# Running an expert's accumulation matmuls ahead of, instead of behind, the next mixer step on TensorE

### Which function is being tuned?

```python
h = modulate(rms_norm(x, g_norm1), shift1, scale1)
proj = h @ w_in
mixed = concat([pool_mixer(a, ...), spatial_gating(u, v, ...)])
x = x + gate1 * (mixed @ w_out)
h = modulate(rms_norm(x, g_norm2), shift2, scale2)
...                                    # top-k of scores: idx, gate
u_e = expert_down[idx]                 # 128 rows of 1024 for each token
v_e = expert_up[idx]
act = gelu(einsum('thkd,td->thk', u_e, h))
x = x + gate2 * einsum('thk,thkd->td', gate * act, v_e)
return rms_norm(x, g_final)
```

### What was edited?

In TensorE's loop over the slots, the call of `add_expert` moves ahead of the mixer steps of the same slot. Nothing is changed on another engine, and no wait, buffer or operation is added or removed. Beyond slot 265 there are no mixer steps, so the stream is the same there.

```diff
             for x in TABLE:
+                add_expert(x)
                 for tile, n in mixer_steps(x.g):
                     mixer(n, tile)
-                add_expert(x)
                 for what, at in WIDE_AT.items():
                     if x.g == at and what[0] == "copy":
                         spread_h2(*what[1:])
```

### What did one profiled run look like?

The page is one execution under the profiler, slowest core; times in us unless marked ns, Lnnn a source line. Parts: engine busy times, 40 slices in busy tenths (PEclk is TensorE's granted clock), DMA queues, the critical chain, the costliest instruction groups (busy, mean ns, idle before and its releaser), DMA issues.

```text
span 2855.6 us, 37916 instructions
## 1 busy us (share of the span) xinstructions
PE 1962.8 (69%) x12940; PEld 898.9 (31%) x12940; DVE 1917.2 (67%) x4729; ACT 1210.1 (42%) x3860; POOL 1121.9 (39%) x1032
## 2 busy tenths in 40 slices
PE   5798898877976676665666767665666666666554
PEld 4454453443542332231322323231322322232110
DVE  5876676775767466677676756677676866676554
ACT  1245454464453344444344444444344544444333
POOL 0033333444434244444444444444444444444332
PEclk9897898888977567665766656565666657565555
DMA  9799999999999999999999999999999999999997
GB/s 404 284 370 397 399 419 403 402 420 412 419 408 398 419 420 421 421 421 421 420 421 420 417 416 413 422 421 421 421 406 421 418 421 405 422 421 421 421 421 311
DMA packets 170230, 1166.39 MB, mean 408 GB/s; under 512 B 19123, under 2 KB 25779, under 8 KB 36790
## 3 DMA queue, kind: packets, MB, share of 16 engines
q0 software_dynamic: 147456, 1073.81, 91.2%
q1 hardware_dynamic: 22582, 90.17, 8.0%
HBM read 1156.03 MB, written 7.86 MB: 408 GB/s over the span
## 4 chain that ended last, share of the span: by engine, by line
DMA 53%; PE 22%; DVE 13%; ACT 6%; issue 3%; SPq 2%; POOL 0%; DVEq 0%; POOLq 0%; ACTq 0%
DMA work<-experts,expert_rows 41%; DMA weights<-experts,expert_rows 8%; PE ps_sum L803 7%; DVE work L1418 6%; PE ps_small L769 4%; PE ps_m L711 3%; DMA work<-w_ada 2%; PE ps_wide L743 2%; PE ps_m L655 2%; PE ps_m L666 1%; ACT weight L1008 1%; ACT diag L1013 1%; DMA vn_u<-x_scratch 1%; SPq L569 1%; PE ps_m L675 1%
## 5 line engine op out<-in xcount | busy, mean ns | idle before, releaser
L607 POOL DMA_INDIRECT work<-experts,expert_rows x930 | 1022.0, 1099 | 1559.6 <-PE ps_sum L803 1393.6
L1418 DVE CUSTOM_DVE_ANT_0 work<-work 128x1024 f32<-128x1024 f32 x930 | 1135.6, 1222 | 727.9 <-DMA work<-experts,expert_rows 726.4
L803 PE MATMUL ps_sum<-work,diag 128*32 128x256 f32 x7440 | 826.1, 529 | 724.7 <-ACT diag L1013 722.5
L1006 ACT ACTIVATE act_out<-act_in 128x1 f32<-128x1 f32 x1024 | 207.5, 203 | 1177.6 <-DVE act_in L1418 1174.3
L803 PEld LDWEIGHTS ps_sum<-work,diag 128*32 128x32 f32 x7440 | 171.6, 127 | 1266.5 <-ACT diag L1013 1189.8
L1013 ACT ACTIVATE diag<-const,weight 128x32 f32<-128x32 f32 x1024 | 329.1, 321 | 33.5
L1008 ACT ACTIVATE weight<-gate,act_out 128x1 f32<-128x1 f32 x1024 | 301.6, 295 | 33.2
L769 PE MATMUL ps_small<-h_t,weights 128*128 128x128 f32 x1344 | 300.6, 393 | 0.0
L769 PEld LDWEIGHTS ps_small<-h_t,weights 128*128 128x128 f32 x1344 | 257.8, 286 | 132.4 <-issue 126.3
L743 PE MATMUL ps_wide<-h_cur,const 32*128 32x512 f32 x260 | 205.9, 882 | 0.8 <-ACT work L979 0.8
L803 PE MATMUL ps_sum<-weights,diag 128*32 128x256 f32 x752 | 89.4, 563 | 107.0 <-ACT diag L1013 99.3
(11 more groups left out here) (175 smaller groups left out, 1674.6 us busy)
## 6 DMA issues: line engine op xcount, KB each, us to landing
work<-sides SPq DMA_DIRECT2D x44, 576.0 KB, 8.4
work<-w_ada SPq DMA_DIRECT2D x12, 2048.0 KB, 23.5
work<-experts,expert_rows POOLq DMA_INDIRECT x930, 15.7
weights<-sides SPq DMA_DIRECT2D x16, 576.0 KB, 37.6
weights<-w_in SPq DMA_DIRECT2D x3, 2048.0 KB, 17.1
x_buf<-x SPq DMA_DIRECT2D x8, 512.0 KB, 11.4
weights<-w_out SPq DMA_DIRECT2D x2, 2048.0 KB, 35.7
x_scratch<-h_buf SPq DMA_DIRECT2D x7, 512.0 KB, 8.2
```

Of the source, the lines that this page charges most:

```text
L607: nc.gpsimd.indirect_dma_start(ring[x.ring], None, experts, bass.IndirectOffsetOnAxis(ap=rows_flat[:, x.column:x.column + 1], axis=0),).th ...
L803: last = nc.tensor.matmul(ps_sum[quarter(c), x.group, :], diag[:, x.ring, :], ring[x.ring][:, D + c * QCOLS:D + (c + 1) * QCOLS], start=x. ...
L1006: nc.scalar.activation(act_out[:, s:s + 1], act_in[:, s:s + 1], ACT.Gelu).then_inc(s_gelu, 1)
L1418: nc.vector.tensor_tensor_reduce(down, down, h2_spread[x.segment % 2], 1.0, 0.0, ALU.mult, ALU.add, act_in[:, x.g % TURN:x.g % TURN + 1]). ...
```

### What were the times without the change?

| | |
|---|---|
| time, median of 3 runs | 2857.36 us (2851.7 to 2863.17) |
| the profiled execution: its time, its span | 2857.36 us, 2855.6 us |
| busy share of the span: PE, DVE, ACT, POOL | 69%, 67%, 42%, 39% |
| HBM traffic | 1156.03 MB read, 408 GB/s over the span |
| chain that ended last: DMA, PE, DVE, ACT | 53%, 22%, 13%, 6% |
| granted clock, mean share of full | 0.699 |

### Did it help?

New time over old: 1.0076, so slower.

The change made the kernel slower: 2879.51 us (median of 6 runs, 2872.1 to 2883.05) against 2856.85 us (median of 6 runs, 2851.7 to 2863.17), a ratio of 1.0076 with a 95% interval of 1.0064 to 1.0087. The profiled execution has a span of 2880.8 us, 25.2 us more than before.

The account below looks back on a forecast made before the run. The prediction took the expert gathers to set the pace in slots 0 to 265. It summed 2857 us, less 1 for buffers freed sooner, plus 2 for TensorE's idling at copies, to 2858 us, range 2843 to 2874 us.

Parts of the forecast that it names:

- Nothing is added, the mixer only moves one slot later against the adds: TensorE between two expert adds: still one mixer step and a slot's other parts, only the mixer step is the one before.
- the sum: Whole kernel: 2857 - 1 + 2 = 2858 us, from buffers freed sooner and TensorE's idling at copies of h_t.
- The DMA share is 1.01, so waits behind it are hidden: Slots 0 to 265: gathers set the pace, share 1.01 from 500 to 600 us; TensorE's and VectorE's waits lie behind them.
- TensorE idles 1.5 us more at each copy of h_t, at most 21 us, of which 2 us show: Projection behind ScalarE's copy: now follows an add needing the next diagonal; two copies, 7 tiles, at most 21 us, 2 taken.
- A buffer comes free one mixer step sooner, once: 0 to 2 us: Ring of gather buffers: one comes free up to about 2 us sooner, once and not per slot; gain 0 to 2 us.
- The way to the other side: From 140 to 900 us: earlier adds win back the dip from 421 to 407 GB/s, up to 25 us, about 2835 us; chance 0.12.

### Why was the prediction wrong?

**The main cause.** The change moved TensorE's mixer steps one slot later, and VectorE, which reads their results at fixed slots of its own in-order stream, did not move. VectorE stalled in front of its mixer steps, and with it the dot products of the next slots. VectorE's three waits for mixer results (at its window sums, its statistics of v and its residual) rose from 17.5 to 51.5 us in all from 150 to 1000 us, the DMA fell from 409 to 388 GB/s between 290 and 700 us, and the time rose by 0.76%, 22.7 us. Two opposite moves show that it is mostly the distance from TensorE's step to VectorE's reader. The changed kernel with VectorE's mixer steps one slot later as well dropped to 1.0034 of the kernel before (1.0023 to 1.0044). The old kernel, TensorE untouched, with VectorE's mixer steps one slot sooner rose to 1.0093 (1.0076 to 1.0109), with VectorE's waits for ScalarE's roots up from 6.0 to 21.6 us too.

How the stalls reach the gathers, which set the pace, is shown in sums and in part argued. A buffer of the 6-deep ring comes free when its slot has been through dot product, diagonal and add. From TensorE's add of slot 40 to that of slot 266, which took 641 us before and 667 us after, TensorE's waits for diagonals rose from 100.4 to 114.4 us and GpSimd's waits for a free buffer from 373.3 to 411.2 us. TensorE was also busy 12.4 us longer there, of which about 10 us are unexplained. After one stall of 6.83 us TensorE's next add waited 2.41 us for its diagonal; after another of 6.21 us the next add did not wait at all.

That queues of VectorE are in order is what the Trainium skill says ("PSUM — Partial Sum Buffer", section "Engine vs sequencer instructions": "ScalarE/VectorE/GpSimdE queues are strict FIFO"). This case's trace agrees: around the stall of 6.21 us in front of a residual, VectorE ran no dot product for 7.5 us (336.92 to 344.43 us), and behind it three of them started within 2.5 us, none with a wait for rows.

**Nothing is added, the mixer only moves one slot later against the adds.** Right as a description: PE's busy time is 1963.0 us after and 1962.8 us before. Wrong as an argument for no cost, and this is the step that failed: the sum had a term for a buffer that comes free sooner and one for TensorE's wait at a copy, and put VectorE's waits for the mixer at nothing without a reason. The prediction weighed what the new order does to TensorE and never asked who reads the mixer's results, and at which slot. With the mixer one slot later and TensorE's other parts kept at their old place the kernel took 1.0079 (1.0061 to 1.0098), all of the loss.

**The DMA share is 1.01, so waits behind it are hidden.** This step failed with it. The share was a mean over 100 us, from 500 to 600 us, and the gathers had little in hand: the first ten microseconds of that stretch stood at 0.95 and 380 GB/s before the change, and with the stalls longer the whole stretch fell to 0.98 and 388 GB/s.

**TensorE idles 1.5 us more at each copy of h_t, at most 21 us, of which 2 us show.** The mechanism did not appear. TensorE's weight load waited 2.6 us for that copy before, from 290 to 1000 us, and that wait is not listed afterwards. The bound happened to have the size of the loss, for another reason.

**A buffer comes free one mixer step sooner, once: 0 to 2 us.** No sign of a gain: GpSimd waited 37.9 us longer for free buffers over the same slots.

**The way to the other side**, that the dip to 407 GB/s comes from buffers freed too late and that earlier adds win it back: they won nothing back, the rate fell to 388 GB/s. What the dip came from stays open, since the DMA share was 1.01 at 407 GB/s as well as at 421 GB/s where no mixer runs. The 25 us of that way would have given 2832 us and not 2835 us. The range of the forecast, 2843 to 2874 us, ended 5.5 us short of the 2879.51 us.

**What VectorE's distance leaves over.** TensorE's other parts of a slot (queries, scores, and the spread of h2 for the dot products) now come behind a mixer step. With this alone, the mixer on time, the kernel took 1.0023 (1.0013 to 1.0033): ScalarE's waits for the spread and the scores went from 67.7 us to 107.0 us. That is of the size of the 0.34% that stayed when VectorE's or both engines' steps were moved along, and is likely what stayed. It was not separated further, and the two costs do not add up: 1.0079 and 1.0023 taken one by one, 1.0076 (1.0064 to 1.0087) together. ScalarE's own stalls in front of its mixer steps seem to carry little: the changed kernel with only ScalarE's mixer steps moved later took 1.0099 (1.0082 to 1.0116), and VectorE's waits for ScalarE's roots rose from 4.9 to 22.2 us by it; with both engines' steps moved later the kernel took the same 1.0034 as with VectorE's alone. Which of VectorE's three readers costs most was not tried, nor whether more distance than in the kernel before would gain.

### What carries over to other kernels?

When engines walk one table in order, moving work on one of them changes its distance to every reader on the others: list the readers, and the waits that they already show, before calling a reorder neutral. Here waits of 17.5 us in all were a sign of little slack; one slot less made them 51.5 us. A DMA share of 1.01 over 100 us doesn't show that the transfers can't be starved, so look at windows of 10 us inside it. And compare waits over equal work, not over equal time: a slower kernel does less in the same window, and some of its waits look smaller.

### What did the runs show that was not expected?

Shifting a reader by one slot cost about as much from either side (1.0076 with the producer later, 1.0093 with the reader sooner, though the latter lengthened other waits too). Equal waits on two engines went with different costs. With the other parts behind the mixer step and the mixer on time, ScalarE's waits for the spread and the scores grew by 39.3 us and the kernel by 0.23%. With the mixer late and the other parts in their place, VectorE's waits for the mixer grew by 42.8 us and the kernel by 0.79%.
